# Two buffers for the sample state's loads, and one outer product moved to GpSimd

### Which function is being tuned?

```python
def step(S, inp):
    r_t, w_t, k_t, v_t, aa_t, bb_t = inp
    sa = jnp.einsum('bhvk,bhk->bhv', S, aa_t)
    S = S * w_t[:, :, None, :] + sa[..., None] * bb_t[:, :, None, :] + v_t[..., None] * k_t[:, :, None, :]
    return S, jnp.einsum('bhvk,bhk->bhv', S, r_t)

xs = tuple(jnp.moveaxis(t, 1, 0) for t in (r, decay, k, v, -kk, kk * a))
S_final, y = lax.scan(step, S0.astype(f32), xs)
```

### What was edited?

S0q gets two buffers; the load of the next turn is put into the DMA queue at the head of a turn, with a semaphore for each buffer. The product of v and k is written by GpSimd into `Stq2`, which lies in the memory of ytok, instead of by DVE into Stq. S1q keeps its one buffer; its store signals one of two semaphores in turn. splf is dropped and ytok used in its place.

```diff
-            S0q = M.alloc("S0q", [128, SQ, 64], F32); S1q = M.alloc("S1q", [128, SQ, 64], F32); Stq = M.alloc("Stq", [128, SQ, 64], F32)
+            S0qs = [M.alloc(f"S0q{i}", [128, SQ, 64], F32) for i in range(2)]; S1qs = [M.alloc("S1q0", [128, SQ, 64], F32)] * 2
+            Stq = M.alloc("Stq", [128, SQ, 64], F32)
...
+            Stq2 = ytok[:, :].rearrange("p (v k) -> p v k", k=64)
+            splf = ytok
...
             for sq in range(64 // SQ):
                 vs = slice(sq * SQ, (sq + 1) * SQ)
                 bc_k = lambda ap: ap[:, vs].unsqueeze(2).to_broadcast([128, SQ, 64])
-                P.dma(S0q[:].rearrange("p v k -> p (v k)"), swkv_d[:, sq * SQ * 64:(sq + 1) * SQ * 64], writes=["S0q"], sem="sin")
-                P.op("dve", lambda e: e.tensor_tensor(out=Stq[:], in0=S0q[:], in1=bc_v(bq(4)), op=ALU.mult), reads=["S0q", "BH"], writes=["Stq"])
+                bi = sq % 2
+                S0q, S1q = S0qs[bi], S1qs[bi]
+                k0, k1 = ("S0q", bi), ("S1q", 0)
+                if sq == 0:
+                    P.dma(S0q[:].rearrange("p v k -> p (v k)"), swkv_d[:, 0:SQ * 64], writes=[k0], sem="sin0")
+                if sq + 1 < 64 // SQ:
+                    P.dma(S0qs[1 - bi][:].rearrange("p v k -> p (v k)"), swkv_d[:, (sq + 1) * SQ * 64:(sq + 2) * SQ * 64], writes=[("S0q", 1 - bi)], sem=f"sin{1 - bi}")
+                P.op("pool", lambda e, bc_k=bc_k: e.tensor_tensor(out=Stq2[:], in0=bc_v(bq(2)), in1=bc_k(bq(3)), op=ALU.mult), reads=["BH"], writes=["ytok"])
+                P.op("dve", lambda e: e.tensor_tensor(out=Stq[:], in0=S0q[:], in1=bc_v(bq(4)), op=ALU.mult), reads=[k0, "BH"], writes=["Stq"])
                 P.op("dve", lambda e, vs=vs: e.tensor_reduce(out=sa_s[:, vs], in_=Stq[:], axis=AX.X, op=ALU.add), reads=["Stq"], writes=["sa_s"])
-                P.op("dve", lambda e: e.tensor_tensor(out=S1q[:], in0=S0q[:], in1=bc_v(bq(1)), op=ALU.mult), reads=["S0q", "BH"], writes=["S1q"])
+                P.op("dve", lambda e: e.tensor_tensor(out=S1q[:], in0=S0q[:], in1=bc_v(bq(1)), op=ALU.mult), reads=[k0, "BH"], writes=[k1])
                 P.op("dve", lambda e, bc_k=bc_k: e.tensor_tensor(out=Stq[:], in0=bc_v(bq(5)), in1=bc_k(sa_s), op=ALU.mult), reads=["sa_s", "BH"], writes=["Stq"])
-                P.op("dve", lambda e: e.tensor_tensor(out=S1q[:], in0=S1q[:], in1=Stq[:], op=ALU.add), reads=["S1q", "Stq"], writes=["S1q"])
-                P.op("dve", lambda e, bc_k=bc_k: e.tensor_tensor(out=Stq[:], in0=bc_v(bq(2)), in1=bc_k(bq(3)), op=ALU.mult), reads=["BH", "S1q"], writes=["Stq"])
-                P.op("dve", lambda e: e.tensor_tensor(out=S1q[:], in0=S1q[:], in1=Stq[:], op=ALU.add), reads=["S1q", "Stq"], writes=["S1q"])
-                P.dma(wkvs_d[:, sq * SQ * 64:(sq + 1) * SQ * 64], S1q[:].rearrange("p v k -> p (v k)"), reads=["S1q"], sem="outs")
+                P.op("dve", lambda e: e.tensor_tensor(out=S1q[:], in0=S1q[:], in1=Stq[:], op=ALU.add), reads=[k1, "Stq"], writes=[k1])
+                P.op("dve", lambda e: e.tensor_tensor(out=S1q[:], in0=S1q[:], in1=Stq2[:], op=ALU.add), reads=[k1, "ytok"], writes=[k1])
+                P.dma(wkvs_d[:, sq * SQ * 64:(sq + 1) * SQ * 64], S1q[:].rearrange("p v k -> p (v k)"), reads=[k1], sem=f"outw{bi}")
```

More of the change, by code:

```diff
@@ L447, in build_program @@
             sa_s = M.alloc("sa_s", [128, 64], F32); y_s = M.alloc("y_s", [128, 64], F32); y_s2 = M.alloc("y_s2", [128, 64], F32)
-            spl = M.alloc("spl", [128, 2, 512], BF16); splf = M.alloc("splf", [128, 512], F32)
+            spl = M.alloc("spl", [128, 2, 512], BF16)
             shT = M.alloc("shT", [128, 14, NS], F32); shtok = M.alloc("shtok", [128, SHIFT_W], F32)
@@ L610, in build_program @@
                 if dst is None:
-                    P.op("act", lambda e, pb=pb: e.activation(out=splf[0:n, :], in_=pb[0:n, :], func=AF.Copy), reads=[pk], writes=["splf"])
+                    P.op("act", lambda e, pb=pb: e.activation(out=splf[0:n, :], in_=pb[0:n, :], func=AF.Copy), reads=[pk], writes=["ytok"])
                 else:
@@ L614, in build_program @@
             P.dma(shs_d[:, :], ptok[0:n, :], reads=["ptok"], sem="outs")
-            P.dma(pls_d[:, 14, :], splf[0:n, :], reads=["splf"], sem="outs")
+            P.dma(pls_d[:, 14, :], splf[0:n, :], reads=["ytok"], sem="outs")
             P.dma(pls_d[:, 0:14, :], spool_d.rearrange("(b j) c -> b j c", j=15)[:, 1:15, :], sem="outs")
@@ L680, in build_program @@
-                P.op("dve", lambda e, bc_k=bc_k: e.tensor_tensor(out=Stq[:], in0=bc_v(bq(2)), in1=bc_k(bq(3)), op=ALU.mult), reads=["BH", "S1q"], writes=["Stq"])
-                P.op("dve", lambda e: e.tensor_tensor(out=S1q[:], in0=S1q[:], in1=Stq[:], op=ALU.add), reads=["S1q", "Stq"], writes=["S1q"])
-                P.dma(wkvs_d[:, sq * SQ * 64:(sq + 1) * SQ * 64], S1q[:].rearrange("p v k -> p (v k)"), reads=["S1q"], sem="outs")
-                P.op("dve", lambda e: e.tensor_tensor(out=Stq[:], in0=S1q[:], in1=bc_v(bq(0)), op=ALU.mult), reads=["S1q", "BH"], writes=["Stq"])
+                P.op("dve", lambda e: e.tensor_tensor(out=S1q[:], in0=S1q[:], in1=Stq[:], op=ALU.add), reads=[k1, "Stq"], writes=[k1])
@@ L684, in build_program @@
+                P.op("dve", lambda e: e.tensor_tensor(out=S1q[:], in0=S1q[:], in1=Stq2[:], op=ALU.add), reads=[k1, "ytok"], writes=[k1])
+                P.dma(wkvs_d[:, sq * SQ * 64:(sq + 1) * SQ * 64], S1q[:].rearrange("p v k -> p (v k)"), reads=[k1], sem=f"outw{bi}")
+                P.op("dve", lambda e: e.tensor_tensor(out=Stq[:], in0=S1q[:], in1=bc_v(bq(0)), op=ALU.mult), reads=[k1, "BH"], writes=["Stq"])
                 P.op("dve", lambda e, vs=vs: e.tensor_reduce(out=y_s[:, vs], in_=Stq[:], axis=AX.X, op=ALU.add), reads=["Stq"], writes=["y_s"])
```

### What does the profiler show before the change?

The page is one execution under the profiler, slowest core; times in us unless marked ns, Lnnn a source line. Parts: engine busy times, 40 slices in busy tenths (PEclk is TensorE's granted clock), DMA queues, the critical chain, the costliest instruction groups (busy, mean ns, idle before and its releaser), DMA issues.

```text
span 2054.5 us, 21842 instructions; the slowest of 8 cores (2024.1 to 2054.5 us)
## 1 busy us (share of the span) xinstructions
PE 1179.5 (57%) x8338; PEld 703.3 (34%) x8406; DVE 942.9 (46%) x1721; ACT 685.1 (33%) x1427; POOL 111.1 (5%) x124
## 2 busy tenths in 40 slices
PE   0210055455465465465465465465437999999997
PEld 0010034334334334333333333333323444444443
DVE  2113626626626635636636636626633333343344
ACT  0120044344344344344343344343333322222233
POOL 0000001001001001001001001001000000000000
PEclk9955576676676676677677677676758999999988
DMA  6621100000000000000000000000043312131011
GB/s 216 208 93 35 57 1 1 1 1 1 1 0 1 1 0 1 1 1 1 1 0 1 1 1 1 1 1 1 1 133 124 105 42 82 42 104 41 32 62 73
DMA packets 23122, 75.35 MB, mean 37 GB/s; under 512 B 4236, under 2 KB 5274, under 8 KB 21850
## 3 DMA queue, kind: packets, MB, share of 16 engines
q1 hardware_dynamic: 23018, 73.96, 11.3%
HBM read 62.85 MB, written 11.56 MB: 36 GB/s over the span
## 4 chain that ended last, share of the span: by engine, by line
PE 40%; DVE 23%; ACT 21%; DMA 11%; issue 4%; SPq 0%; DVEq 0%; ACTq 0%
PE ps L112 40%; ACT L L112 5%; ACT RN L112 3%; DVE Yw L112 3%; DMA stgm<-w_up 3%; ACT hnb L112 2%; ACT UA L112 2%; DVE ART L112 2%; DMA stgw<-w_in 1%; ACT E L112 1%; DVE gst L112 1%; ACT rl L112 1%; DMA S0q<-swkv 1%; ACT L112 1%; DVE L L112 1%
## 5 line engine op out<-in xcount | busy, mean ns | idle before, releaser
L112 PE MATMUL ps<-WDN,actT 128*128 128x512 bf16 (+1 forms) x1064 | 245.7, 385 | 9.0 <-DVE actT L112 7.3
L112 PE MATMUL ps<-H2T,WUP 128*128 128x512 bf16 x1004 | 231.2, 390 | 1.8 <-issue 0.5
L112 ACT ACTIVATE L<-ps 128x512 bf16<-128x512 f32 x192 | 113.5, 600 | 204.4 <-PE ps L112 204.4
L112 ACT ACTIVATE rl<-ps 128x512 bf16<-128x512 f32 (+1 forms) x160 | 82.2, 514 | 285.3 <-PE ps L112 212.5
L112 PE MATMUL ps<-hT,WIN 128*128 128x257 bf16 (+1 forms) x1040 | 156.2, 320 | 2.2 <-ACT SG L112 2.2
L112 PEld LDWEIGHTS ps<-WDN,actT 128*128 128x128 bf16 (+1 forms) x1088 | 105.6, 98 | 144.7 <-DVE actT L112 21.6
L112 PE MATMUL ps<-CB,Yo 128*128 128x128 bf16 (+1 forms) x68 | 10.0, 299 | 252.9 <-DVE Yo L112 252.9
L112 PEld LDWEIGHTS ps<-H2T,WUP 128*128 128x128 bf16 x1024 | 102.1, 100 | 128.3 <-issue 28.4
L112 DVE TENSOR_TENSOR Q<-ps,Q 128x512 bf16<-128x512 f32 x192 | 131.0, 689 | 28.0 <-PE ps L112 25.6
L112 DVE SCALAR_TENSOR_TENSOR X<-ps,rs,X 128x512 f32<-128x512 f32 x128 | 96.0, 750 | 97.8 <-PE ps L112 97.4
L112 PEld LDWEIGHTS ps<-hT,WIN 128*128 128x128 bf16 x1040 | 115.6, 122 | 44.4 <-ACT SG L112 4.5
(11 more groups left out here) (203 smaller groups left out, 2030.9 us busy)
## 6 DMA issues: line engine op xcount, KB each, us to landing
stgm<-w_up SPq DMA_DIRECT2D x32, 512.0 KB, 4.7
stgm<-w_down SPq DMA_DIRECT2D x32, 512.0 KB, 4.1
stgw<-w_in SPq DMA_DIRECT2D x8, 1152.0 KB, 6.6
X<-x SPq DMA_DIRECT2D x16, 512.0 KB, 14.2
y<-X SPq DMA_DIRECT2D x16, 512.0 KB, 2.6
stgw<-w_out SPq DMA_DIRECT2D x8, 512.0 KB, 4.0
S0q<-swkv SPq DMA_DIRECT2D x8, 256.0 KB, 3.2
wkv_s<-S1q SPq DMA_DIRECT2D x8, 256.0 KB, 2.2
```

Source lines behind the costliest of these rows:

```text
L112: ins = getattr(e, name)(*a, **k)
```

### How long did it take before?

| what | before |
|---|---|
| time, median of 2 runs | 2044.49 us (2044.21 to 2044.76) |
| the profiled execution: its time, span of its slowest core (core 0) | 2056.43 us, 2054.5 us |
| busy, share of the span | PE 57%, DVE 46%, ACT 33%, POOL 5% |
| core 0, 182 to 191 us (first turn) | DVE 5.71 us, POOL 0.00, PE 0.00, PE clock 0.50 |
| core 0, 191 to 251 us (the other seven turns) | DVE 42.66 us, POOL 0.00, PE 0.00, PE clock 0.50 |
| core 0, 272 to 1430 us (prompt mixer) | PE 618.22, DVE 595.71, POOL 107.64 us, PE clock 0.70 |
| core 0, 1430 to 2054 us (MLP) | PE 529.53, DVE 258.70 us, PE clock 0.91 |
| S0q<-swkv, 256 KB: issue to landing | 2.8 to 3.3 us |
| wkv_s<-S1q, 256 KB: issue to landing | 2.0 to 2.5 us |
| BHR<-bhrows, the DMA ahead of the first S0q load | issued at 180.19 us, 2.01 us in the chain that ended last |

### Did it help?

The edit saved 0.91% of the run time.

The changed kernel took 2027.03 us in the median of 13 runs; the kernel before, timed beside it, took 2046.28 us in the median of 12. The ratio is 0.9909, with a 95% interval of 0.9885 to 0.9932, so 18.6 us less (14 to 24). In some executions of any of these kernels, four of the six with one buffer and an earlier load among them, one die runs slowed; the medians count these, while the ratios, the spans, the rows and the times of that kernel leave them out. The rows after come from a second profile of the changed kernel (2034.93 us; spans of 2004.0 to 2033.4 us).

What follows compares the result with a forecast made beforehand. In the sample tokens' state update, some 66 us, everything waits for DVE and its loads. Savings of 16.3, 5.8 and 1.4 us sum to 23.5; less 1 to 2 for waits leaves 22, so 2022.5 us, range 2014 to 2034.

Steps and rivals of the forecast that it cites:

- The wait for the load goes: Sample tokens' state update: DVE's 2.33 us idle until S0q lands vanishes from seven turns, 16.3 us saved.
- One DVE step of 0.72 us goes from each of eight turns: State update: the product of v and k leaves DVE, 0.72 us in each of 8 turns, 5.8 us saved.
- The first load goes out earlier: Start of the state update: the first load no longer waits for the BHR load, 1.4 us saved.
- GpSimd's work is hidden: State update: GpSimd's product takes about 2.1 us within about 5 us available, hidden unless sharing memory access slows DVE.
- The single S1q buffer may turn into a wait: State update: store lands 2.0 to 2.5 us after the addition, rewrite at 2.8; 1 to 2 us off, semaphores included.
- a lower clock for the stages behind: TensorE's long stages, reached earlier, get a lower clock; a 30 us loss would make 22 us gain 8 us loss, 2053 us.

### Why was the prediction right?

The prediction was 22 us of gain, 2022.5 us with a range of 2014 to 2034; measured were 18.6 us (14 to 24), 2027.03 us. The main cause of the gain is that DVE no longer waits for the next piece of the sample state, whose load stood in the DMA queue behind the turn's store. Before, DVE stood idle for 1.7 to 2.8 us in each of seven turns (2.18 us in the mean), in a stretch in which no other engine had work and behind which a barrier stood. With the early loads alone, the product left on DVE, a turn took 6.27 us instead of 8.42 and the kernel 13.7 us less (ratio 0.9933). With the product alone on GpSimd it took 7.2 us less (0.9965).

- *The wait for the load goes, 16.3 us.* Right, a little large: with the whole change DVE waits for a load only before the first turn. The forecast took the first wait of core 0, 2.33 us, for all seven; they add up to 15.9 us on that core and to 15.2 in the mean of the cores.
- *One DVE step of 0.72 us goes from each of eight turns, 5.8 us.* Right, a little large: the turn fell from 6.27 us with the loads alone to 5.62 with the whole change, 0.65 us, so 5.2 us in eight turns. The addition that takes GpSimd's product starts 0.79 us after the one before it (185.47 to 186.26 on core 2), where 0.72 was usual. It is the one step that reads what another engine wrote; that the 0.07 us is the price of this is not shown.
- *The first load goes out earlier, 1.4 us.* Right: on a semaphore that it does not share with the BHR load it is issued 0.47 us behind that load instead of 2.0 us. From the issue of BHR to the first DVE step it took 4.9 us before (core 0) and 3.4 after (182.82 - 179.38, core 2).
- *GpSimd's work is hidden.* Right, for a price that was read too high: it was put at 2.1 us, twice the 1041 ns of a product of 256 columns, and took 1.04 us alone and 1.55 us beside DVE. That product of 256 columns had itself started beside a busy DVE (last section). DVE's own instructions stayed at 0.69 us.
- *The single S1q buffer may turn into a wait, 1 to 2 us with the semaphores.* Right in kind, and uneven. The store has to land before DVE writes S1q again 2.8 us later. In one profiled execution six cores never waited; two, whose stores landed in 3.3 us in the median, lost 3.0 and 3.3 us, 0.8 us in the mean of eight. In another only one core waited, 0.7 us once. The slowest core of the first was one of these two, but the other ended at 2013.0 us, ahead of three that had not waited.
- *Way to the other side: a lower clock for the stages behind.* Not seen: from the end of the update to the end of the core it took 1788.0 us before and 1787.7 after in the mean of eight cores, and the mean clock was 0.773 and 0.776.

By these measurements the three gains come to 21.8 us, where the forecast added up 23.5. The 1 to 2 us that it took off for waits happen to cover this excess: six cores had no wait for a store, and their update was 21.6 us shorter. That 22 us lies so near to it is in part luck.

The middle of the forecast lies 3.4 us above the measured gain, inside the interval. The traces give 21.6 us on six cores and 18 on the two whose stores landed late. The metric is the slowest core, whose span varies from run to run by more than that, so how much of the 3.4 us is the store's lateness and how much is scatter stays open.

What the prediction had not asked is whether the second buffer was needed. It was not, for the loads, while the product stayed on DVE: with one buffer and the load merely put into the queue right after its last reader, ahead of the store, a turn again took 6.27 us and the kernel 2030.54 and 2033.75 us. Whether that still holds with the product on GpSimd was not tried. Of the turn of 5.62 us, 2.0 pass before the load can go out and, as in that run, 2.6 to 3.3 until it lands, so an estimate from these numbers leaves it 0.3 to 1.0 us to spare. With the whole change loads landed as late as 4.5 us on one core, and DVE did not wait for them, since they had gone out a turn ahead; with one buffer a load so late would be waited for (2.0 + 4.5 is more than 5.62). So the order of the queue gives the gain, and the second buffer room for late loads.

### What carries over to other kernels?

When an engine waits for a load each turn, look first at where the load stands in its queue. Here it stood behind the store, which had to wait for the turn's last addition, though its buffer had been free for 3 us by then; moving it up removed the wait as a second buffer did. Before giving a step to another engine, read whether the receiving engine has the time (here 1.55 us of 5.6) and whether the step is on the bound engine's path even while that engine also waits: a load issued at the end of the work moves up with it, so both gains nearly add (16.3 and 6.1 us in the update alone, 21.6 together on the cores that did not wait for a store). Before pricing a step on another engine, look at what ran beside the row that the price is taken from.

### What did the runs show of the hardware?

GpSimd's product of 128x512 f32 took 1.04 us in the first turn, while DVE stood still, and 1.55 us in the seven others, where it started 0.04 us after a DVE instruction with two inputs in SBUF; the DVE instructions took 0.69 us throughout. So the 0.5 us fell all on GpSimd's side. The Trainium skill, "SBUF — State Buffer", section "Who interferes with whom", says that such a DVE instruction and a GpSimd instruction that reads SBUF contend. By that rule one of the two has to wait, and the trace fits it; a store and a load went out at the same time, and no run separated these.

Unexpected was also that this product of 512 columns took no longer than the prompt mixer's product of 256 columns on the same engine (1041 ns, f32 to bf16). The trace of the kernel before shows what ran beside the latter (core 0):

```profile
309.06 0.68 DVE L112 TENSOR_TENSOR_SCAN CUM<-restart,SG 128x256 f32<-128x256 f32 x1
309.22 1.04 POOL L112 TENSOR_TENSOR RKB<-Rb,KF 128x256 bf16<-128x256 f32 x1 [6.11 <-DVE KF L112]
```

All 32 of these products start 0.16 to 0.17 us into this DVE instruction and end 0.51 to 0.53 us behind it. That is half of the 1.04 us that 512 columns took alone, so an estimate from these rows is that the product of 256 columns first waits for DVE and then works for 0.52 us; the forecast of 2.1 us would then have doubled a wait along with the work. This is not shown: the two products also differ in the type of the output and in broadcast inputs, and the product beside DVE in the update ends 0.90 us behind the DVE instruction, not 1.04.

With the whole change the same store of 256 KB landed in 2.0 to 2.2 us on one core and in 3.3 us in the median on another of the same execution; on the two cores with late stores the loads were late too (4.1 and 3.3 us in the median, 2.7 to 2.9 on the others). With the loads alone all stores landed in 2.0 to 2.2 us on every core. Why is open.
